# A decoder layer on eight cores: four split units to a group in the last phase, and reordered work lists

### Which function is being tuned?

```python
def _decoder_layer(x, pos, pool_prev, cache_k, cache_v, page_table, layer, p):
    h = _rms_norm(x, p['g_mix'], RMS_EPS)
    z = h @ p['w_in']                       # u, q, k, v and the gates
    ...
    merged = (gate_pool * (pool_out @ p['w_pool_proj'])
              + gate_attn * (o.reshape(B, T, D_ATTN) @ p['w_attn_proj']))
    x = x + merged @ p['w_o']
    h2 = _rms_norm(x, p['g_mlp'], RMS_EPS)
    x = x + jnp.square(jax.nn.relu(h2 @ p['w_up'])) @ p['w_down']
    ...
```

### Which lines change?

`PHASE3` is grouped by up to four units in place of two. PE takes the high products of four units one behind the other and then their four low products. That holds for `attn`, for `wo` and `up` from unit 4 on, and for `down`: 72 units, in 18 groups where there were 36. Pairs of phases 1 and 2, `together`, the buffers and the banks stay as they are. Both lists are permuted through all phases; no item is added or dropped. The core of the diff, with the part of the VectorE list around `attn`, `wo` and the first `up` units (attn 0 to 7 are splits 49 to 56, wo 57 to 64, up 65 to 96, down 97 to 128):

```diff
-GROUPS = grouped(PHASE1, 2) + grouped(PHASE2, 2) + grouped(PHASE3, 2)
+GROUPS = grouped(PHASE1, 2) + grouped(PHASE2, 2) + grouped(PHASE3, 4)
...
-    ("split", 55), ("attn", 0), ("split", 56), ("split", 57), ("split", 58), ("attn", 2), ("split", 59), ("mg", 0),
-    ("mg", 2), ("attn", 4), ("split", 60), ("split", 61), ("attn", 6), ("mg", 4), ("split", 62), ("mg", 6),
-    ("split", 63), ("split", 64), ("split", 65), ("split", 66), ("wo", 0), ("wo", 2), ("wo", 4), ("split", 67),
-    ("x1", 0), ("x1", 1), ("x1", 2), ("split", 68), ("x1", 3), ("wo", 6), ("x1", 4), ("x1", 5), ("x1", 6),
...
+    ("split", 55), ("attn", 0), ("split", 56), ("split", 57), ("attn", 2), ("split", 58), ("attn", 4), ("mg", 0),
+    ("mg", 2), ("attn", 6), ("split", 59), ("split", 60), ("mg", 4), ("mg", 6), ("split", 61), ("split", 62),
+    ("split", 63), ("split", 64), ("wo", 0), ("wo", 2), ("split", 65), ("split", 66), ("split", 67), ("wo", 4),
+    ("x1", 0), ("x1", 1), ("split", 68), ("x1", 2), ("x1", 3), ("wo", 6), ("x1", 4), ("x1", 5), ("x1", 6),
...
+    ("split", 79), ("split", 80), ("up", 8), ("up", 10), ("split", 81), ("relu", 0), ("relu", 1), ("split", 82),
+    ("split", 83), ("up", 12), ("up", 14), ("split", 84), ("split", 85), ("split", 86), ("split", 87), ("up", 16),
+    ("up", 18), ("split", 88), ("split", 89), ("split", 90), ("relu", 2), ("split", 91), ("up", 20), ("up", 22),
```

More of the change, by code:

```diff
@@ L250, in v_unit @@
     return UNIT_NO[("V", h)]
[L254 to L263, removed]
[4 rows of a table removed]
-    ("O", 2), ("split", 33), ("map", 4), ("V", 3), ("O", 3), ("map", 5), ("gate", 9), ("gate", 8), ("exp", 6),
[4 rows of a table removed]
[L273 to L314, removed]
-    ("split", 45), ("smax",), ("gate", 11), ("ovar", 1), ("scoef",), ("odg", 1), ("vw", 0), ("gate", 10),
-    ("vw", 1), ("vw", 2), ("vw", 3), ("gate", 12), ("gate", 15), ("pool", 0), ("osmp",), ("split", 49),
-    ("split", 50), ("gate", 14), ("oinv", 1), ("gate", 13), ("ovar", 2), ("pool", 1), ("ohl", 0), ("oinv", 2),
-    ("pool", 2), ("ohl", 1), ("pool", 3), ("split", 51), ("split", 52), ("split", 53), ("split", 54),
-    ("split", 55), ("attn", 0), ("split", 56), ("split", 57), ("split", 58), ("attn", 2), ("split", 59), ("mg", 0),
-    ("mg", 2), ("attn", 4), ("split", 60), ("split", 61), ("attn", 6), ("mg", 4), ("split", 62), ("mg", 6),
-    ("split", 63), ("split", 64), ("split", 65), ("split", 66), ("wo", 0), ("wo", 2), ("wo", 4), ("split", 67),
-    ("x1", 0), ("x1", 1), ("x1", 2), ("split", 68), ("x1", 3), ("wo", 6), ("x1", 4), ("x1", 5), ("x1", 6),
-    ("x1", 7), ("split", 69), ("split", 70), ("split", 71), ("split", 72), ("up", 0), ("up", 2), ("split", 73),
-    ("split", 74), ("split", 75), ("split", 76), ("n2",), ("up", 4), ("split", 77), ("up", 6), ("split", 78),
-    ("split", 79), ("split", 80), ("relu", 0), ("up", 8), ("up", 10), ("split", 81), ("split", 82), ("split", 83),
-    ("relu", 1), ("up", 12), ("split", 84), ("split", 85), ("up", 14), ("up", 16), ("relu", 2), ("split", 86),
-    ("split", 87), ("split", 88), ("split", 89), ("up", 18), ("split", 90), ("split", 91), ("relu", 3), ("up", 20),
-    ("up", 22), ("split", 92), ("split", 93), ("split", 94), ("up", 24), ("up", 26), ("split", 95), ("split", 96),
-    ("relu", 4), ("split", 97), ("relu", 5), ("split", 98), ("split", 99), ("up", 28), ("split", 100), ("up", 30),
-    ("split", 101), ("split", 102), ("relu", 6), ("relu", 7), ("split", 103), ("split", 104), ("split", 105),
-    ("split", 106), ("split", 107), ("split", 108), ("split", 109), ("split", 110), ("split", 111), ("split", 112),
-    ("split", 113), ("split", 114), ("down", 0), ("down", 1), ("split", 115), ("split", 116), ("split", 117),
-    ("split", 118), ("split", 119), ("split", 120), ("split", 121), ("split", 122), ("split", 123), ("split", 124),
-    ("split", 125), ("split", 126), ("split", 127), ("down", 2), ("down", 3), ("down", 4), ("down", 5),
-    ("split", 128), ("down", 6), ("down", 7), ("nf",)]
@@ new lines @@
+ACT_ITEMS = [("first", 0), ("xc", 0), ("xc", 1), ("xc", 2), ("first", 1), ("x", 1), ("x", 2), ("split", 0),
+    ("x", 3), ("x", 4), ("split", 1), ("x", 5), ("x", 6), ("x", 7), ("hsum",), ("split", 2), ("split", 3),
+    ("kept", 0, 0), ("kept", 0, 1), ("kept", 0, 2), ("kept", 1, 0), ("split", 4), ("kept", 1, 1), ("h", 0),
+    ("h", 1), ("split", 5), ("split", 6), ("split", 7), ("split", 8), ("split", 9), ("kept", 1, 2), ("u", 0),
+    ("u", 1), ("q", 0), ("split", 10), ("u", 2), ("kout", 0), ("split", 11), ("u", 3), ("split", 12),
+    ("split", 13), ("q", 1), ("q", 2), ("q", 3), ("split", 14), ("split", 15), ("split", 16), ("split", 17),
+    ("split", 18), ("kout", 1), ("kout", 2), ("q", 4), ("q", 5), ("split", 19), ("q", 6), ("q", 7), ("xn", 0),
+    ("kept", 3, 0), ("xn", 1), ("xn", 2), ("lambdas",), ("xn", 3), ("xn", 4), ("kept", 3, 1), ("xn", 5),
+    ("ksmp", 0), ("kept", 3, 2), ("xn", 6), ("exp", 0), ("gate", 0), ("gate", 3), ("map", 0), ("gate", 1),
+    ("exp", 1), ("gate", 2), ("gate", 4), ("map", 1), ("xn", 7), ("kout", 3), ("exp", 2), ("gate", 5), ("V", 0),
[4 rows of a table added]
+    ("O", 3), ("map", 4), ("map", 5), ("gate", 9), ("ksmp", 1), ("gate", 8), ("qsplit",), ("exp", 6), ("ax", 2, 0),
[4 rows of a table added]
+    ("gate", 11), ("O", 7), ("osq", 1), ("sexp",), ("awc",), ("gate", 10), ("grp", 0), ("split", 49),
+    ("split", 50), ("grp", 1), ("grp", 2), ("grp", 3), ("gate", 12), ("gate", 15), ("gate", 14), ("split", 51),
+    ("split", 52), ("osmp",), ("gate", 13), ("split", 53), ("ohl", 0), ("ohl", 1), ("sig", 1), ("split", 54),
+    ("split", 55), ("split", 56), ("attn", 0), ("attn", 2), ("split", 57), ("mg", 0), ("split", 58), ("split", 59),
+    ("split", 60), ("split", 61), ("attn", 4), ("split", 62), ("attn", 6), ("mg", 2), ("mg", 4), ("mg", 6),
+    ("split", 63), ("split", 64), ("split", 65), ("split", 66), ("split", 67), ("wo", 0), ("wo", 2), ("split", 68),
+    ("x1", 0), ("split", 69), ("x1", 1), ("x1", 2), ("x1", 3), ("split", 70), ("wo", 4), ("split", 71),
+    ("split", 72), ("wo", 6), ("x1", 4), ("split", 73), ("x1", 5), ("x1", 6), ("x1", 7), ("split", 74),
+    ("split", 75), ("split", 76), ("up", 0), ("up", 2), ("split", 77), ("split", 78), ("split", 79), ("relu", 0),
+    ("split", 80), ("split", 81), ("split", 82), ("up", 4), ("up", 6), ("split", 83), ("split", 84), ("split", 85),
+    ("up", 8), ("split", 86), ("up", 10), ("relu", 1), ("relu", 2), ("up", 12), ("up", 14), ("split", 87),
+    ("split", 88), ("relu", 3), ("split", 89), ("up", 16), ("up", 18), ("split", 90), ("split", 91), ("split", 92),
+    ("split", 93), ("split", 94), ("up", 20), ("up", 22), ("relu", 4), ("relu", 5), ("split", 95), ("up", 24),
+    ("up", 26), ("split", 96), ("split", 97), ("split", 98), ("split", 99), ("split", 100), ("split", 101),
+    ("up", 28), ("up", 30), ("relu", 6), ("relu", 7), ("split", 102), ("split", 103), ("split", 104),
+    ("split", 105), ("split", 106), ("split", 107), ("split", 108), ("split", 109), ("down", 0), ("down", 1),
+    ("split", 110), ("split", 111), ("split", 112), ("split", 113), ("split", 114), ("split", 115), ("split", 116),
+    ("split", 117), ("split", 118), ("split", 119), ("split", 120), ("split", 121), ("down", 2), ("split", 122),
+    ("down", 3), ("down", 4), ("split", 123), ("split", 124), ("split", 125), ("split", 126), ("ysq", 0),
+    ("down", 5), ("down", 6), ("split", 127), ("split", 128), ("ysq", 1), ("down", 7), ("ysq", 2), ("ysq", 3),
+    ("ysq", 4), ("ysq", 5), ("ysq", 6), ("ysq", 7), ("nf",)]
@@ new lines @@
+DVE_ITEMS = [("first", 0), ("first", 1), ("x", 0), ("x", 1), ("xsum", 1), ("x", 2), ("xsum", 2), ("split", 0),
+    ("x", 3), ("xsum", 3), ("split", 1), ("x", 4), ("xsum", 4), ("x", 5), ("x", 6), ("xsum", 5), ("xsum", 6),
+    ("x", 7), ("xsum", 7), ("hsum",), ("var",), ("diag",), ("split", 2), ("split", 3), ("tables", 0),
+    ("rotate", 0, 0), ("tables", 1), ("tables", 2), ("hsc", 0), ("hsc", 1), ("h", 0), ("h", 1), ("split", 4),
+    ("rotate", 0, 1), ("split", 5), ("split", 6), ("split", 7), ("split", 8), ("u", 0), ("rotate", 0, 2),
+    ("rotate", 1, 0), ("rotate", 1, 1), ("u", 1), ("split", 9), ("q", 0), ("u", 2), ("split", 10), ("u", 3),
+    ("split", 11), ("split", 12), ("q", 1), ("split", 13), ("q", 2), ("rotate", 1, 2), ("rotate", 2, 0),
+    ("split", 14), ("split", 15), ("rotate", 2, 1), ("q", 3), ("split", 16), ("rotate", 2, 2), ("split", 17),
+    ("q", 4), ("q", 5), ("split", 18), ("split", 19), ("q", 6), ("q", 7), ("rotate", 3, 0), ("ropes",), ("xn", 0),
+    ("xn", 1), ("lambdas",), ("xn", 2), ("xn", 3), ("rotate", 3, 1), ("xn", 4), ("mask", 0), ("rotate", 3, 2),
+    ("coef", 0), ("comb", 0), ("mask", 1), ("map", 0), ("xn", 5), ("coef", 1), ("comb", 1), ("mask", 2),
+    ("map", 1), ("xn", 6), ("xn", 7), ("ax", 0, 0), ("ax", 0, 1), ("mask", 3), ("coef", 2), ("comb", 2),
+    ("ax", 0, 2), ("ax", 0, 3), ("split", 28), ("ax", 0, 4), ("ax", 0, 5), ("coef", 3), ("comb", 3), ("ax", 0, 6),
```

(29 more changed lines are left out.)

### Where does the old version spend its time?

How to read it: one execution, slowest core, us unless ns; L and a number is a source line. 1 busy time by engine, 2 the same in 40 slices (tenths; PEclk the granted TensorE clock), 3 DMA queues, 4 the chain that set the end, 5 groups by cost and what they waited for, 6 DMA issues and landing times.

```text
span 444.3 us, 8672 instructions; the slowest of 8 cores (438.9 to 444.3 us)
## 1 busy us (share of the span) xinstructions
PE 403.1 (91%) x3454; PEld 365.2 (82%) x3454; DVE 330.6 (74%) x532; ACT 239.7 (54%) x419; POOL 63.1 (14%) x99
## 2 busy tenths in 40 slices
PE   1998998997989499999989999799978999999994
PEld 0787897986878177998978989799878999999993
DVE  1586479856849488555465749877999999999984
ACT  3766027024422365434468324444877999799921
POOL 0001120322033303480000130201004000000000
PEclk9997999999999799999999999989989999999999
DMA  5897804357383995509237051995799999999501
GB/s 138 253 304 234 228 18 144 91 124 214 124 247 78 339 317 161 236 3 326 100 114 243 0 217 28 308 342 171 241 320 326 319 344 322 328 326 339 199 1 48
DMA packets 30263, 91.28 MB, mean 205 GB/s; under 512 B 5200, under 2 KB 9168, under 8 KB 30096
## 3 DMA queue, kind: packets, MB, share of 16 engines
q1 hardware_dynamic: 26576, 79.36, 55.8%
q0 software_dynamic: 3648, 11.39, 8.3%
HBM read 83.81 MB, written 2.19 MB: 194 GB/s over the span
## 4 chain that ended last, share of the span: by engine, by line
PE 62%; DVE 7%; ACT 4%; issue 3%; DVEq 0%; ACTq 0%
PE ps L783 19%; PE ps L776 9%; PE ps L790 9%; PE ps L1007 8%; PE ps L1004 4%; PE ps L973 3%; PE ps L842 2%; PE ps L843 2%; PE ps L849 2%; DVE w_lo L1422 2%; PE ps L988 1%; ACT w_hi L1176 1%; DVE prob L1619 1%; ACT n_hi L1230 0%; ACT prob_first L1237 0%
## 5 line engine op out<-in xcount | busy, mean ns | idle before, releaser
L1422 DVE TENSOR_TENSOR w_lo<-w_raw,w_hi 128x1024 bf16<-128x1024 f32 (+1 forms) x110 | 127.9, 1210 | 12.1 <-ACT w_hi L1176 11.7
L1176 ACT ACTIVATE w_hi<-w_raw 128x1024 fp32r<-128x1024 f32 (+1 forms) x110 | 109.2, 1041 | 22.6 <-issue 13.9
L842 PE MATMUL ps<-x_hi,w_hi 128*128 128x342 f32 x144 | 47.8, 336 | 0.0
L1007 PE MATMUL ps<-weightsT,n_hi 128*128 128x512 f32 (+7 forms) x256 | 47.0, 319 | 0.0
L843 PE MATMUL ps<-x_lo,w_hi 128*128 128x342 f32 x144 | 46.4, 326 | 0.0
L1007 PEld LDWEIGHTS ps<-weightsT,n_hi 128*128 128x128 f32 x256 | 41.9, 190 | 4.5 <-issue 2.0
L783 PE MATMUL ps<-x_hl,w_hi 128*128 128x260 f32 x256 | 35.1, 288 | 0.7 <-DVE x_hl L1460 0.7
L783 PE MATMUL ps<-ff_hl,w_hi 128*128 128x260 f32 x256 | 34.6, 287 | 0.0
L783 PE MATMUL ps<-h_own,w_hi 128*128 128x260 f32 x176 | 27.0, 299 | 6.7 <-DVE u_all L1586 1.8
L783 PEld LDWEIGHTS ps<-x_hl,w_hi 128*128 128x128 f32 x256 | 31.7, 188 | 1.0 <-DVE x_hl L1460 0.9
L1189 ACT ACTIVATE low<-ps,g_mix 128x256 f32<-128x256 f32 x32 | 14.9, 472 | 32.0 <-PE ps L1004 32.0
(11 more groups left out here) (244 smaller groups left out, 738.2 us busy)
## 6 DMA issues: line engine op xcount, KB each, us to landing
w_raw<-in_w_units SPq DMA_DIRECT2D x126, 512.0 KB, 12.0
k_raw<-k_rot POOLq DMA_DIRECT2D x32, 128.2 KB, 5.3
n_raw<-in_x_keys_n SPq DMA_DIRECT2D x8, 512.0 KB, 10.1
x_raw<-in_x_keys_t SPq DMA_DIRECT2D x7, 513.0 KB, 16.5
x_own<-in_x_own_t SPq DMA_DIRECT2D x1, 1032.0 KB, 16.1
w_raw<-in_w_units SPq DMA_DIRECT2D x4, 256.0 KB, 9.2
out_u_t<-u_all POOLq DMA_DIRECT2D x1, 576.0 KB, 4.8
out_k_t<-k_own POOLq DMA_DIRECT2D x4, 130.0 KB, 4.0
```

The lines of the kernel that those rows point to most:

```text
L842: pe.matmul(out, hi_[:, w], x_hi[:, c, kt], start=kt == 0, stop=False)
L1007: mm = pe.matmul(out[:, :, RUN * kt:], n_hi[:, kt, d], at_hl[:, :, a0:a1], start=kt == 0, stop=False)
L1176: act.activation(w_hi[HI[j]][:, part], w_raw[RAW[j]][:, part], ACT.Copy).then_inc(s_whi, 1)
L1422: dve.tensor_tensor(w_lo[RAW[j]][:, part], w_raw[RAW[j]][:, part], w_hi[HI[j]][:, part].bitcast(F32), ALU.subtract).then_inc(s_wlo, 1)
```

### How fast was the old version?

| | before |
|---|---|
| median of 3 runs | 447.18 us (446.32 to 483.77) |
| profiled execution, its own time | 446.1 us |
| its span on the slowest core | 444.3 us (cores 438.9 to 444.3) |
| PE busy | 403.1 us, 91% |
| DVE busy | 330.6 us, 74% |
| ACT busy | 239.7 us, 54% |
| DMA | 91.28 MB, mean 205 GB/s |
| a low split on DVE (L1422) | 110 of them, mean 1210 ns |
| a high split on ACT (L1176) | 110 of them, mean 1041 ns |
| high matmul of `up`, 260 columns (L783) | 256 of them, mean 288 ns |

### What was predicted before the run?

PE was taken to bound the kernel from 340 to 436 us, with VectorE close behind. Grouping's 1.6 us plus the lists' 0.5 to 1 us, about 2.3 us off 447.2, gave 444.9 us (441.5 to 448.5).

### Faster or slower?

The kernel now needs 0.89% more time.

The changed kernel takes 451.7 us in the median, the kernel before 447.02 us: a ratio of 1.0089, with a 95% interval of 1.0071 to 1.0107. By the ratio it is slower by about 4 us, in twelve runs of each.

What follows compares the result with a forecast made beforehand.

Steps and rivals of the forecast that it cites:

- What the grouping saves: Phase 3 on PE: 18 fewer changes between high and low products at 0.09 us each, 1.6 us saved.
- That the permutations of the early phases cancel: Phases 1 and 2: the reordered lists were expected to cancel in time, to within 1.5 us.
- That the lists gain 0.5 to 1 us at the start of wo: Before wo's first merged tiles: one low split less, one attn pair more on VectorE; 0.5 to 1 us off a 2.5 us wait.
- The way to the other side: Banks returning late: 0.7 us stall in each of seven up groups, plus list losses in the merge, giving 450 us.

### Why was the prediction wrong?

- **The time.** 444.9 us was predicted (441.5 to 448.5) and 451.7 us measured. By the ratio of 1.0089 the changed kernel is about 4 us slower, where 2.3 us less were forecast. The main cause of the slowdown is the new order of the early phases, which costs 2.7 us by itself; the late half of the lists together with the groups costs 1.6 us by itself. Against the forecast the early half is off by 2.7 us and the late half, which was to gain 2.3, by 3.9.
- **What the grouping saves: right, a little too large.** The prediction took 0.09 us for a change from high to low products and back, 18 changes, 1.6 us. In `down`, with eight groups of four for sixteen pairs, PE needed 46.27 us in place of 46.83, 0.07 us a change, so 1.3 us in all. The 0.09 us came from a single distance of 2.91 us between two pairs; the mean in `down` is 46.83 / 16 = 2.93.
- **That the permutations of the early phases cancel: wrong, and the main cause.** They were passed over with a margin of 1.5 us and no row. With the new order in the early phases alone, and all else as before, the kernel took 449.84 us against 447.11: 2.7 of the 4 us. Two places make most of it. One is a copy on ScalarE that empties the PSUM banks which the first scores write: it was put behind two normalisations of x blocks that were still being loaded. On the slowest core the block landed at 150.65 us and the copy began at 151.72, where before it followed PE's products at 138.72. The gap before the scores grew from 8.0 to 9.6 us in the mean, and to 10.7 us and more on the three cores that were latest at the first key chunk, which is how the slowest core lost more than the mean (4.1 against 2.9 us). The other is one low split that was put in among VectorE's emptyings of PSUM that the transposes of head 2 wait for, which cost some cores 2 us. With these two items moved back and the rest of the new early order kept, the kernel took 447.51 us, a ratio of 1.001 (0.999 to 1.003) to the kernel before.
- **That the lists gain 0.5 to 1 us at the start of wo: wrong in sign.** The prediction saw that VectorE has one split less and one attn pair more ahead of the first merged tiles, took the wait for the last low split of `wo` as unchanged, and had no term for the wait for the first tiles of `up`. The wait for the first merged tiles stayed at 2.5 us. On the slowest core the one for the low splits grew from 0.9 to 1.9 us, since another attn pair now stood ahead of the last two splits, and on all eight cores the one for the first tiles of `up` grew from 0.7 to 1.8 us; VectorE idled 1.86 us there at an item whose products were not ready, while splits stood behind it. The stretch from the first `wo` to the first `up` product grew from 16.2 to 17.8 us, with pairs as with groups. With two moves in VectorE's list it took 16.6 us. In the kernel before it took 16.2 us on all eight cores, whether PE waited 1.0 or 2.2 us in it and at a granted clock of 0.80 or of 0.90: by these figures PE does not set it, and the order of VectorE's items, as the two moves show, does.
- **The way to the other side: a real mechanism, but not what made the changed kernel slow.** Banks that come back too late were priced at 450 us. With groups of four on the old lists PE does wait for banks in `wo` and `up` (1.3 and 1.6 us on one core, where the kernel before had 0.4 and none), both stretches grow by 2.7 us, and the kernel takes 452.09 us. The changed kernel has no wait for a bank in either, and its `up` takes 48.9 us. So the new late lists were needed by the groups: the late half of the change with its own lists costs 1.6 us, groups on the old lists 4.4 (by the ratio) to 5. And the banks are not gone for good: with the early and late items moved back PE waits 1.5 to 1.8 us for a bank of `wo` on seven of eight cores, and the stretch stays 0.4 us above the 16.2 us of the kernel before.
- **The sum.** Early order +2.7 us and late half +1.6 us, each measured against the kernel before, make 4.3; the change measured about 4. With all four items moved and groups of four the ratio is 0.9996 (0.9971 to 1.0021).
- **What stays open.** With the copy moved back, the gap before the first scores is 8.7 to 9.2 us in the mean and not 8.0. The traces put the rest to the queries: their shuffle transfers, which the scores wait for too, land 8.7 us behind the start of the last key chunk's low products in the changed kernel and 7.9 us in the kernel before, as VectorE waited 1.4 us for a key copy that stood behind one more normalisation. No run moved that copy. And what is left of the 1.3 us that the groups save, with all items moved, lies inside the interval.

### What carries over to other kernels?

When an engine works through a fixed list, a reordering is read item by item: which item does another engine wait for, and does one that waits for a DMA or for products not yet made stand ahead of it? Such a place can cost 2 us on a core whose busy times hardly change, and here one of them hit the latest cores hardest. A grouping that holds back results (here pairs that come one behind the other, banks asked for sooner) must be judged together with the order of the engine that empties them: the same groups cost 4.4 to 5 us with one order and nothing measurable with another. And a part of a diff that is called "reordered" deserves rows of its own in the sum, also where it lies far from the named change.

### What did the runs show of the hardware?

- A change from 260-column fp32r products to 130-column bf16 ones and back costs PE 0.07 us: with the same lists, 32 units took 46.83 us with 16 such changes and 46.27 with 8.
- VectorE and GpSimd hold each other up. The split with two SBUF inputs, 1.22 us by itself, took 2.29 us when it began at 187.44 us within a GpSimd operation of 185.87 to 188.64: the rest after GpSimd's end is 1.1 us, nearly one whole split. The next case, an operation of 1.28 us by itself, took 2.47 us from 191.05 with GpSimd busy until 192.45, which leaves 1.07. The Trainium skill, "SBUF — State Buffer", section "Who interferes with whom", says that a VectorE instruction with two SBUF inputs contends with a GpSimd instruction that reads SBUF and that the one that comes second is blocked until the first ends; by that rule, the trace agrees, to within 0.2 us. So a split's price depends on when GpSimd's input landed: on another core GpSimd began at 187.12 us and the split, begun at 186.22, took 1.22. The other way round the same GpSimd operation took 2.77 us when it began 0.87 us before the end of a VectorE instruction with two SBUF inputs, and 2.22 us when it began 0.32 us before one: 1.90 us behind that end both times.
- In the `wo` stretch the granted clock was 0.89 to 0.90 on five cores and 0.80 to 0.81 on three in the kernel before, 0.81 on all eight in the changed one, of levels of 1.2 and 2.4 GHz. On the slowest core of the changed kernel the lower level reached on into the first products of `up`: 0.54 in the first 2.5 us, against 1.00 on the seven others, and the stretch took 49.9 us there against 48.7. That core had the longest waits for low splits, 1.9 us against 1.0 to 1.8; no run separates the one from the other.
